# Strassen pairs whose accumulators the scalar engine copies out, with two pairs fewer and more fill later

## The edit

The a/b tile needs 8 columns of weights, so high and low parts are put side by side as 16 columns: it takes 32 matmuls where it took 48, and a small matmul folds the two halves. A second gate tile is made plainly ahead of the pairs. Eight pairs are left: z, six for the convolution, z. ScalarE copies accumulators X (after product 1), Y (after 5), X again (after 6) and W (after 4) into four buffers of their own, products 6, 3 and 7 wait for those copies, and VectorE adds to them afterwards. ScalarE does the first tap and silu in one pass with the Silu function; VectorE did silu from a tanh. The fill grows from 13 to 15 tiles in the delta stage and from 10 to 11 in attention, and its places are spread anew.

```diff
-        G_AB, G_GATE, G_VA, G_FILL = 0, 1, 2, 6
+        G_AB, G_GATE, G_VA, G_FILL = 0, 1, 3, 7
...
-        S_PAIRS = [(CONV, 0), (GATE, 1), (CONV, 2), (GATE, 3), (CONV, 4), (ZB, 0), (CONV, 6), (ZB, 2), (CONV, 8), (CONV, 10)]
+        S_PAIRS = [(ZB, 0), (CONV, 0), (CONV, 2), (CONV, 4), (CONV, 6), (CONV, 8), (CONV, 10), (ZB, 2)]
...
-        B_FILL = [(GA, 5), (GA, 6), (GA, 7), (ZA, 0), (GB, 0), (GB, 1), (ZA, 1), (GB, 2), (ZA, 2), (GB, 3), (ZA, 3),
+        B_FILL = [(GA, 2), (GA, 3), (GA, 4), (ZA, 0), (GA, 5), (GA, 6), (ZA, 1), (GA, 7), (GB, 0), (ZA, 2), (GB, 1), (GB, 2), (ZA, 3),
                   (QK, 1, 0), (QK, 0, 0)]
-        C_FILL = [(QK, 1, 1), (QK, 0, 1), (QK, 1, 2), (QK, 0, 2), (QK, 1, 3), (QK, 0, 3), (GB, NK - 1), (GB, 4), (GB, 5), (GB, 6)]
+        C_FILL = [(QK, 1, 1), (QK, 0, 1), (GB, NK - 1), (QK, 1, 2), (QK, 0, 2), (GB, 3), (QK, 1, 3), (QK, 0, 3), (GB, 4), (GB, 5), (GB, 6)]
...
-        B_FIRST, B_STEPS = 98, 65
-        B_AT = {"state": 0, "products": 4, "v_new": 6, "update": 10, "X": 36, "Y4": 40, "X4": 44, "V4": 47, "out": 47,
-                "Y5": 51, "V5": 54, "Y6": 58, "V6": 61}
+        B_FIRST, B_STEPS = 104, 77
+        B_AT = {"state": 0, "products": 4, "v_new": 6, "update": 10, "X": 48, "Y4": 52, "X4": 56, "V4": 59, "out": 59,
+                "Y5": 63, "V5": 66, "Y6": 70, "V6": 73}
...
+            def split_ab(b):
+                pool.wait_ge(w_hi_ready.sem, w_hi_ready.at(G_AB * 2 + b))
+                raw, hi = [t[:, b, :].rearrange("p (k n) -> p k n", k=4) for t in (w_raw, w_hi)]
+                pool.tensor_tensor(hi[:, :, 8:16], raw[:, :, 0:8], hi[:, :, 0:8].bitcast(F32), ALU.subtract)\
+                    .then_inc(w_lo_ready.sem, 1)
...
+            def take_part(p, part):
+
+                product, bank = {"X1": (1, "X"), "Y5": (5, "Y"), "X2": (6, "X"), "W": (4, "W")}[part]
                 act.wait_ge(f_used.sem, f_used.at(p, s_place(p, product)))
...
+                if p > 0:
+                    act.wait_ge(quarter_out.sem, quarter_out.at(p - 1, {"X1": 1, "Y5": 4, "X2": 2, "W": 3}[part]))
+                act.activation(tmps[part][:, :], PS[:, s_banks(p)[bank], :], ACT.Copy).then_inc(tmp_ready.sem, 1)
+
+            def first_tap(c):
+                p = S_PAIRS.index((CONV, c // 2 * 2))
+                act.wait_ge(quarter_out.sem, quarter_out.at(p, 2 * (c % 2) + 2))
+                act.activation(conv_out[:, c, :], pre[c % 2][:, 0:SEQ], ACT.Copy, scale=half_conv[:, c, 0:1]).then_inc(conv_first.sem, 1)
+
+            def conv_silu(c):
+                act.wait_ge(conv_acc.sem, conv_acc.at(CONV_TILES.index(c)))
+                act.activation(conv_out[:, c, :], conv_out[:, c, :], ACT.Silu, scale=2.0).then_inc(conv_done.sem, 1)
...
-            split_hi(G_GATE, 0)
-            for k in range(2):
+            for b in range(2):
+                split_hi(G_GATE, b)
+            for half in range(2):
+                take_bank(stg[0:16, 1, half * HALF:(half + 1) * HALF], G_AB, G_AB, half)
+            for k in range(4):
                 t_round(1, k)
-            for half in range(2):
-                take_bank(stg[0:8, 1, half * HALF:(half + 1) * HALF], G_AB, G_AB, half)
-            for k in range(2, 4):
-                t_round(1, k)
...
             whole(gate_tile)
+            whole(projection(G_GATE + 1, G_GATE + 1))
...
-                if product == 6:
-                    pe.wait_ge(quarter_out.sem, quarter_out.at(p, 1))
-                elif product == 3:
-                    pe.wait_ge(tmp_ready.sem, tmp_ready.at(p, TMP_Y5))
-                elif product == 7:
-                    pe.wait_ge(quarter_out.sem, quarter_out.at(p, 2))
+                over = {6: "X1", 3: "Y5", 7: "X2"}
+                if product in over:
+                    pe.wait_ge(tmp_ready.sem, tmp_ready.at(p, PARTS.index(over[product]) + 1))
...
+            quarter(0, 1)
+            for p, (kind, m) in enumerate(S_PAIRS):
+                more = p + 1 < N_PAIRS
+                if more:
+                    weight_sum(p + 1, "S1")
+                    weight_sum(p + 1, "S2")
+                quarter(p, 2)
+                if more:
+                    weight_sum(p + 1, "S3")
+                    weight_sum(p + 1, "S4")
                 if kind == CONV:
...
+                    for n in range(1, TAPS):
+                        tap(m, n)
+                quarter(p, 3)
+                quarter(p, 4)
                 if kind == CONV:
...
+                    for n in range(1, TAPS):
+                        tap(m + 1, n)
+                if more:
+                    quarter(p + 1, 1)
```

## The program it belongs to

```
h = RMSNorm(x)
[qA,kA,vA,zA, qB,kB,vB,zB, aB,bB, gate] = h @ W_in
yA = DiffAttn(qA,kA,vA) * silu(zA)            # block-causal, 4 heads, two softmaxes each
yB = RMSNorm(GatedDeltaNet(silu(conv4(qB,kB,vB)), aB, bB)) * silu(zB)   # 4 heads, chunks
m  = sigmoid(gate_A) * (yA @ W_upA) + sigmoid(gate_B) * (yB @ W_upB)
x  = x + m @ W_out
```

## Baseline

| | |
|---|---|
| time, median of 3 runs | 1013.81 us (1011.9 to 1017.68) |
| the profiled execution | 1014.31 us |
| its span | 1012.6 us |
| TensorE (PE) busy | 923.9 us, 91%, 5131 matmuls |
| VectorE (DVE) busy | 684.1 us, 68% |
| ScalarE (ACT) busy | 402.8 us, 40% |
| GpSimd (POOL) busy | 359.4 us, 35% |
| mean granted clock of TensorE | 0.969 |
| chain that ended last | PE 69%, DVE 16%, issue 7%, POOL 4%, ACT 3% |

### One profiled run, no edit

How to read it: one execution, slowest core, us unless ns; L and a number is a source line. 1 busy time by engine, 2 the same in 40 slices (tenths; PEclk the granted TensorE clock), 3 DMA queues, 4 the chain that set the end, 5 groups by cost and what they waited for, 6 DMA issues and landing times.

```text
span 1012.6 us, 14581 instructions
## 1 busy us (share of the span) xinstructions
PE 923.9 (91%) x5131; PEld 753.1 (74%) x5131; DVE 684.1 (68%) x1511; ACT 402.8 (40%) x840; POOL 359.4 (35%) x267
## 2 busy tenths in 40 slices
PE   7568889898977989998998999999999989999998
PEld 5446768677865877877777777878878768888887
DVE  6877573858585376675777636676867666655895
ACT  6332324334314424432333424655565564112431
POOL 4474454444433431212221223231413312224562
PEclk9788999999999999998999999999999999999999
DMA  6041322131441221212120103100001002333603
GB/s 215 11 146 41 96 61 84 42 94 52 135 136 31 53 63 53 63 34 78 27 63 22 54 22 114 31 24 21 22 22 32 21 22 88 100 93 117 254 35 124
DMA packets 77423, 70.79 MB, mean 70 GB/s; under 512 B 4434, under 2 KB 63020, under 8 KB 77356
## 3 DMA queue, kind: packets, MB, share of 16 engines
q1 hardware_dynamic: 75116, 67.81, 21.7%
q10 hardware_dynamic: 2240, 2.12, 0.7%
HBM read 55.22 MB, written 14.70 MB: 69 GB/s over the span
## 4 chain that ended last, share of the span: by engine, by line
PE 69%; DVE 16%; issue 7%; POOL 4%; ACT 3%; DMA 1%; SPq 0%; DVEq 0%; ACTq 0%; POOLq 0%
PE PS L1619 11%; PE PS L1617 11%; PE PS L1621 11%; PE PS L1725 4%; PE PS L1726 4%; PE PS L1727 4%; DVE conv_out L2331 3%; PE PS L2135 3%; PE PS L2137 3%; PE PS L2136 3%; PE PS L2015 2%; PE PS L1990 2%; ACT prob L1421 2%; POOL r_qk L987 1%; PE PS L2008 1%
## 5 line engine op out<-in xcount | busy, mean ns | idle before, releaser
L1617 PE MATMUL PS<-h_hi,w_hi 128*128 128x512 f32 x464 | 191.8, 413 | 21.2 <-ACT stg L1089 10.9
L864 POOL TENSOR_TENSOR w_lo<-w_raw,w_hi 128x512 fp32r<-128x512 f32 x60 | 88.2, 1471 | 295.3 <-ACT w_hi L1049 286.3
L1621 PE MATMUL PS<-h_hi,w_lo 128*128 128x512 f32 x464 | 192.4, 415 | 0.0
L1619 PE MATMUL PS<-h_lo,w_hi 128*128 128x512 f32 x464 | 190.5, 411 | 0.0
L1617 PEld LDWEIGHTS PS<-h_hi,w_hi 128*128 128x128 f32 x464 | 89.2, 192 | 40.0 <-issue 15.5
L1619 PEld LDWEIGHTS PS<-h_lo,w_hi 128*128 128x128 f32 x464 | 89.3, 192 | 16.9 <-issue 1.5
L1621 PEld LDWEIGHTS PS<-h_hi,w_lo 128*128 128x128 f32 x464 | 89.0, 192 | 15.1
L2331 DVE SCALAR_TENSOR_TENSOR conv_out<-pre,half_conv,conv_out 128x1024 f32<-128x1024 f32 x36 | 63.8, 1773 | 0.9
L1421 ACT ACTIVATE prob<-PS,nm,r_qk 128x1024 f32<-128x1024 f32 (+7 forms) x64 | 52.6, 828 | 19.3 <-DVE nm L2684 19.2
L2680 DVE TENSOR_REDUCE mx<-PS 128x1 f32<-128x1024 f32 (+7 forms) x64 | 48.3, 755 | 11.0 <-PE PS L1995 10.9
L1049 ACT ACTIVATE w_hi<-w_raw 128x512 fp32r<-128x512 f32 x60 | 37.7, 628 | 38.7 <-PE PS L1621 36.8
(11 more groups left out here) (335 smaller groups left out, 2277.4 us busy)
## 6 DMA issues: line engine op xcount, KB each, us to landing
w_raw<-in_w_in SPq DMA_DIRECT2D x78, 256.0 KB, 3.0
s_raw_slots<-in_w_in SPq DMA_DIRECT2D x20, 256.0 KB, 2.8
x_in<-in_x SPq DMA_DIRECT2D x8, 512.0 KB, 7.7
zv<-gate_dram SPq DMA_DIRECT2D x8, 512.0 KB, 4.3
out_sb<-in_x SPq DMA_DIRECT2D x4, 1024.0 KB, 12.6
out<-out_sb SPq DMA_DIRECT2D x16, 256.0 KB, 2.2
gate_dram<-stg SPq DMA_DIRECT2D x5, 512.0 KB, 2.9
z_dram<-stg SPq DMA_DIRECT2D x4, 512.0 KB, 3.0
```

Of the source, the lines that this page charges most:

```text
L864: pool.tensor_tensor(lo[:, b, :], w_raw[:, b, :], hi[:, b, :].bitcast(F32), ALU.subtract)\
L1617: pe.matmul(dst, w, hi, start=first, stop=False)
L1619: pe.matmul(dst, w, lo, start=False, stop=False)
L1621: mm = pe.matmul(dst, lo_w, hi, start=False, stop=last)
```

## On the chip

New time over old: 0.936, so faster.

The changed kernel takes 950.4 us (median of 4 runs, 949.5 to 951.5) beside 1015.7 us for the kernel before on the same chip: a ratio of 0.936 (95% interval 0.932 to 0.940).

The account below looks back on a forecast made before the run. The prediction took TensorE, busy 91% of the span, to bound the kernel, so only its idle time and amount of work count. Sum: 1013.8 - 26 - 5 + 3 - 12 - 2 = about 972 us, range 957 to 990.

Parts of the forecast that it names:

- front: a/b tile and gate tiles: At the front, a/b copies coming first give about 7 us back, with 2 to 3 us of new waits.
- pairs: waits on VectorE: In the Strassen stage, products wait for ScalarE copies alone: about 26 of 29.6 us of waits come back.
- delta stage: Twelve more fill matmuls ahead of each of eight waits before the triangular inverse cover about 12 of 16.4 us.
- attention: In attention, the 6.1 us of waits for the softmax may shrink by 2 us.
- eight matmuls more: Over the kernel, 184 matmuls go and 192 come; eight more at 413 ns cost 3 us.
- The price of a matmul: Each of the eight extra matmuls was charged 413 ns, 3 us in all.
- VectorE's load: In convolution tiles, VectorE loses the first tap and both silu passes, keeping three taps of 1773 ns.
- The rival: ScalarE becomes the new deadline, the front gains nothing, fill only lengthens later stages: 1022 us; chance of slower 0.03.

## Afterwards

### Why the kernel became faster by more than was predicted

**The main cause.** Waits of TensorE went, and with each of the longer ones a stretch at half clock (1.2 in place of 2.4 GHz) behind it. Idle time fell from 88.7 to 35.6 us, 53 us, and busy time by 10.8 us although the count of matmuls rose from 5131 to 5147. The largest part lies in the Strassen pairs. There TensorE had waited 29.6 us for sums that VectorE made late; now it waits for short ScalarE copies, and no such wait is left. Making TensorE wait for VectorE's sums again in the changed kernel, and nothing else, cost 47 us (997.9 beside 950.4): 33.6 us of idle time and 13.9 of busy time. Giving VectorE its first taps and its half of silu back cost 17 us (967.2), with VectorE then busy 39.4 of 40 us in the middle of the pairs. So the lifted deadlines weigh most, and VectorE's lighter load is needed too. The second part is the delta stage: spacing its fill as before, with the same work in all, cost 18 us (968.8). The costs of undoing parts one at a time need not add up to the gain: they make 82 us, and the gain is 65. No run puts back the old order of the pairs, the front or the fill of attention; what those are worth is read from the traces alone.

Why VectorE was late was only in part what the prediction said. It put all of the 29.6 us down to the convolution that stands ahead in VectorE's order. The longest wait, 12.1 us, is in the first pair, where no convolution has come yet: VectorE was still making the sums and remainders of activations that the products read (`conv_out` is only their scratch space there). VectorE's last two rows before that wait's end, and TensorE's:

```profile
74.24 4.62 DVE L2273 TENSOR_TENSOR t_lo<-conv_out,t_hi 128x512 fp32r<-128x512 f32 x4
78.78 0.68 DVE L2320 TENSOR_TENSOR pre<-PS,tmp_a 128x512 f32<-128x512 f32 x1
```

```profile
79.52 0.80 PE L1725 MATMUL PS<-t_hi,s_hi 128*128 128x512 f32 x1 [12.07 <-DVE pre L2320]
```

The remedy held for both kinds, because a copy by ScalarE stands behind neither: in the changed kernel the same product of the first pair waits 0.5 us for its copy.

**What the sum left out.** The prediction charged each wait its own length and took the matmuls' speed as given. That was the step that failed. The sum had 42 us in it, 45 of them from idle time and 3 against for work. The profiles show 53 us from idle time, and the busy time, forecast to rise by 3, fell by 11. So of the 22 us that were missed 14 lie in busy time (all but about 1 us of it speed, the rest the price of eight matmuls) and 8 in idle time. By stage the idle time gave 27 us in the pairs, 12 in the delta stage, 7 between the two, 5 in attention, 1 at the front and 2 elsewhere, where 26, 12, 0, 2, 5 and 0 were forecast.

The busy time shows in the steps. Behind a wait of 3.35 us in the kernel before, the matmuls of 128x512 started 0.43 us apart in place of 0.23, at a granted clock of 0.61 of full over 3.8 us, a mean of the levels 1.2 and 2.4 GHz. The test was to fill seven such waits with 13 useless matmuls each: the kernel before became 10 us faster (1006.8 beside 1017.0, ratio 0.990, interval 0.988 to 0.992), and its mean granted clock rose from 0.969 to 0.983. The changed kernel has 0.989.

The Trainium skill, "TensorE: Matmul & The Clock Gate", section "Wait — 56ns, not 53.3ns?", gives 426.7 ns from start to start for 512 columns on the slow clock, with which the 0.43 us of this trace agrees; on the fast clock it gives 215.7 ns, where the trace shows about 0.229 us. The Trainium skill, on the same page, section "HAM oscillation — how this bites in real kernels", prices throttled time at the share of the clock that is withheld: by the mean granted clocks that would be an estimate of 21 us here (31 less 10). The trace shows a busy time that fell by 11 us only. Part of the withheld clock lay over idle time: during the wait of 12.1 us in the first pair the granted clock was 0.59, about 5 us withheld with no matmul to slow.

**Term by term**, with the stages' lengths read from the first and last instruction of a line, and matmuls priced at the 0.229 us from start to start that undisturbed stretches show (so each figure is an estimate):

| term | predicted gain | measured |
|---|---|---|
| front: a/b tile and gate tiles | 5 | -2 |
| pairs: waits on VectorE | 26 | 35 |
| from the pairs' end to the delta stage | 0 | 7 |
| delta stage | 12 | 20 |
| attention | 2 | 4 |
| eight matmuls more | -3 | -2 |

The measured column makes 62 of the 64 us between the two profiles' spans; the rest is spread over the other stretches.

- Pairs: ten took 233.4 us, of which 840 matmuls are 192.4; eight take 160.1 with 672, or 153.9. So 41 us lost became 6. The forecast of the idle time was right to 1 us (29.7 us of it became 2.6); the other 8 us of the 35 are matmuls that no longer ran slowly: the mean granted clock over the pairs rose from 0.94 to 0.99.
- Delta: its length stayed at 207 us with 84 fill matmuls more, 19 us of work that came free. The eight waits ahead of the first level of the inverse fell from 16.4 to 2.8 us, 14 us where 12 were forecast. The first of them (3.2 us, then 1.9) ends where this stage begins and so counts to the stretch before. Three, of 3.2 to 3.3 us, had had the slow clock behind them: 0.64 over 4.5 us, 0.57 over 7.6 and 0.79 over 8.0.
- Between these stages, 83.2 us became 77.2 with six more fill matmuls. The prediction had nothing for it. Waits ahead of matmuls of 128x512 fell from 8.0 to 2.7 us there, beside the first wait of the delta stage. Before, the last convolution tile's taps and silu ran on VectorE after the last pair, and the changed order ends with a z pair; that this is the reason is not shown, for no run isolates this part.
- Attention: from the first scores to the last it takes 215.8 us (549.5 to 765.3) where it took 205.1 (619.4 to 824.5), 10.7 more, with 65 more fill matmuls in it, 14.9 us of work. The waits for the softmax fell from 6.1 to 1.7 us, twice what was forecast.
- The front was wrong in sign. The first pair starts at 68.5 us in place of 58.9, 9.6 later, for a tile more (48 matmuls, 11.0 us) and 16 matmuls fewer (3.7), which make 7.3. The wait of 10.9 us for the a/b copies was only moved: those copies now come first, but the splits of the second gate tile's weights stand behind four roundings in ScalarE's order, and the first of those waits for VectorE. TensorE then waits 9.5 us for the weights of that tile. The two rows of the changed kernel's trace, ScalarE and then TensorE:

```profile
44.58 0.63 ACT L1101 ACTIVATE t_hi<-conv_out 128x512 fp32r<-128x512 f32 x1 [12.26 <-DVE conv_out L2279]
```

```profile
54.76 0.80 PE L1613 MATMUL PS<-h_hi,w_hi 128*128 128x512 f32 x1 [9.50 <-POOL w_lo L857]
```

- The price of a matmul was mis-sized: 413 ns is a record's mean duration, and records overlap; from start to start it is 0.229 us at full clock. Both for the eight extra matmuls and for how much wait a number of fill matmuls can cover, the step is the price to use.
- VectorE's load was misread, in no term of the sum: the prediction took two silu passes of each tile off VectorE, and the trace of the kernel before has one, 12 multiplies for 12 tiles.

**The rival.** It was said that ScalarE, in order, would become the new deadline, that the front would gain nothing and that the later fill would only lengthen its stages, for 1022 us. The front did gain nothing. The rest did not happen: waits of the pairs on ScalarE are 1.3 us in all (0.8 and 0.5), ScalarE is busy for 43% of the span, and the fill lengthened attention alone, by less than its work.

### What to carry to other kernels

Charge a wait of the engine that bounds the kernel with what follows it too: look at the steps between the first instructions behind it and at the granted clock there. Where a dependent chain leaves the engine idle, place work that has to be done anyway into the gap; moved work was free in the delta stage (84 matmuls in no added time) and cost most of its price in attention (10.7 us for 65), where there was little left to fill. Before you call a wait removed, follow the in-order queue of the engine that releases it: a reordering can hand the same wait to the next item in that queue.

### What the runs showed of the hardware that was not expected

- Work without use made a kernel faster: 91 matmuls, about 21 us at 0.229 us each, put into seven waits, took 10 us off.
- In one Strassen pair of the kernel before, the granted clock was 0.61 over 104.2 to 108.0 us behind a wait of 3.35 us, and 1.00 from 104 to 108 us when 13 matmuls had filled the wait but for 0.44 us.
- Silu of a 128x1024 tile took ScalarE 1.05 us in one pass; the Tanh of the same size had taken it 1.06 us, and VectorE had needed 1.8 us on average (1.2 to 2.3) for the multiply behind that.
